# SSD head group: latent outputs read the context through its scores and a rank-two decay, instead of through context states

## What was changed

The states of the context are dropped. In their place the latent tokens read the context tokens directly: the scores of the 256 context keys against the 512 latent queries are made once for each group of 8 heads (two more `group_piece` products, copied to `cbx`), and each head multiplies them by a decay of rank two, exp(forward decay at the key) x exp(forward at the query) plus the same backward. The factors are two rows of 256 + 512 numbers for each head, made by ScalarE, written to DRAM (`cross_d`) and loaded into `xrow`; `context_decays` multiplies them on TensorE with 2 contracted rows into two PSUM banks (two products of 128 x 512 a head), `context_weights` multiplies those by `cbx` on VectorE into `Dx`, and `pair_products` takes two more key chunks of `xtok` with `Dx` where it had the two state products. The exponentials of `Cb`, GpSimd's product with C, `weighted_x`, `states` and `state_copy` go. The decays of head 0 are computed by ScalarE between its copies of the first scores, and some of `x_transposes` and `x_copies` change places. The diff is cut; lines with only ... stand for what is left out.

```diff
-        xal = nc.alloc_sbuf_tensor_at("xal", [P, 2, 2, P], F32, offset=act_hi_at + 8 * DM)
-        ssS = nc.alloc_sbuf_tensor_at("ssS", [P, 2, 2, P], F32, offset=act_hi_at + 8 * DM + 2048)
+        Dx = [sb(f"Dx{i}", [P, 2 * LAT], offset=49152 + 8 * LAT * i) for i in range(2)]
+        Dx += [nc.alloc_sbuf_tensor_at(f"Dx{i}", [P, 2 * LAT], F32, offset=zst_at + 8 * LAT * (i - 2)) for i in (2, 3)]
+        cbx = nc.alloc_sbuf_tensor_at("cbx", [P, 2 * LAT], F32, offset=zst_at + 16 * LAT)
+        xrow = nc.alloc_sbuf_tensor_at("xrow", [P, CTX + LAT], F32, offset=zst_at + 24 * LAT)
+        r_E = nc.alloc_sbuf_tensor_at("r_E", [32, 2, LAT], F32, offset=zst_at)
+        cross_d = dram("cross_d", (SSD_HEADS, 2, CTX + LAT))
-        Cb = sb("Cb", [P, 2, 2, LAT], offset=49152)
-        Cb2 = nc.alloc_sbuf_tensor_at("Cb2", [P, 2, 2, LAT], F32, offset=zst_at)
...
-                    sp.wait_ge(g_out, G_OUT0 + 32)
+                    sp.wait_ge(g_out, G_OUT0 + 96)
...
                         sp.dma_start(rows[:, h % 2], src).then_inc(rows_in[h % 2], 16)
+                        if h >= 4:
+                            sp.wait_ge(cross_mm, h - 3)
+                        sp.dma_start(xrow[32 * (h % 4):32 * (h % 4) + 2, :], cross_d[h]).then_inc(rows_in[h % 2], 16)
...
-                        pool.wait_ge(cb_exp, CB_EXP0 + h + 1)
-                        c, C = c_of(h), bct[:, 1, 0:LAT] if h < 8 else rdiag[:, 0:LAT]
...
-                        pool.tensor_tensor(c, c, C.unsqueeze(1).broadcast_to([P, 2, LAT]), ALU.mult).then_inc(cbeta_done, 1)
...
-                B, C, out = bct[:, 0], rdiag if g else bct[:, 1], bank((4, 6, 7, 0, 1, 4)[i] if g else 4 + i % 2)
+                B, C, out = bct[:, 0], rdiag if g else bct[:, 1], bank((6, 7, 0, 1, 4, 5, 6)[i] if g else (4, 5, 4, 5, 4, 5, 7)[i])
...
                 else:
-                    for c in range(2):
-                        last = pe.transpose(out[:, c * P:c * P + P], B[:, LAT + c * P:LAT + c * P + P], ident[:])
+                    last = pe.matmul(out[:], B[:, LAT + (i - 5) * P:LAT + (i - 4) * P], C[:, 0:LAT], start=True, stop=True)
...
-                    pe.wait_ge(ct_put, 2)
+                    pe.wait_ge(ct_put, 1)
+                    pe.wait_ge(cb_put, 7)
...
@@ -1138,9 +1126,28 @@
                         group_piece(0, i - 2)
                     elif m == 5:
                         group_piece(0, i + 2)
+                        if i == 3:
+                            group_piece(0, 6)
                     elif m == 6 and i == 0:
                         x_transposes(0)
+                    elif m == 7 and i >= 2:
+                        context_decays(i - 2)
                 return step
+
+            def context_decays(h):
...
+                at = 32 * (h % 4)
+                pe.wait_ge(rows_in[h % 2], ROWS_IN0 + 32 * (h // 2 + 1))
+                if h == 0:
+                    pe.wait_ge(evac, n0 + 7)
+                else:
+                    pe.wait_ge(cross_done, h)
+                if h == 8:
+                    pe.wait_ge(cb_put, 13)
+                for c in range(2):
+                    last = pe.matmul(bank(4 + c)[:], xrow[at:at + 2, c * P:c * P + P], xrow[at:at + 2, CTX:CTX + LAT],
+                                     start=True, stop=True)
+                last.then_inc(cross_mm, 1)

...
-            def states(p):
-
-                pe.wait_ge(xal_done, 2 * p + 2)
-                pe.wait_ge(cb_put, 7 if p >= 4 else 6)
-                if p:
-                    pe.wait_ge(ss_put, p)
-                for c in range(2):
-                    last = pe.matmul(bank(5)[:, 0:2 * P], Btok[:, c], xal[:, c].rearrange("t d f -> t (d f)"),
-                                     start=c == 0, stop=c == 1)
-                last.then_inc(s_mm, 1)
-
-            def state_products(p):
+                             between=between_tiles(m))
...
+            def pair_products(p, between=None):

...
-                pe.wait_ge(cbeta_done, 2 * p + 2)
-                pe.wait_ge(ss_put, p + 1)
+                pe.wait_ge(m_done, 2 * p + 2)
+                pe.wait_ge(cross_done, 2 * p + 2)
                 if p >= 2:
                     pe.wait_ge(y_put, p - 1)
-                if p == 4:
-                    pe.wait_ge(cb_put, 12)
-                for k in range(2):
+                for c in range(6):
                     for f in range(2):
-                        last = pe.matmul(y[64 * f:64 * f + 64, 0:LAT], ssS[:, p % 2, k, 64 * f:64 * f + 64], c_of(2 * p + f)[:, k],
-                                         start=k == 0, stop=False)
-                last.then_inc(cb_read, 1)
-
-            def pair_products(p, between=None):
-
-                y = slot(p % 2)
-                pe.wait_ge(m_done, 2 * p + 2)
-                for c in range(4):
-                    for f in range(2):
-                        pe.matmul(y[64 * f:64 * f + 64, 0:LAT], xtok[:, p % 2, c, 64 * f:64 * f + 64],
-                                  Dm[(2 * p + f) % 4][:, c * LAT:c * LAT + LAT], start=False, stop=c == 3)
+                        h = 2 * p + f
+                        D = Dm[h % 4][:, c * LAT:c * LAT + LAT] if c < 4 else Dx[h % 4][:, (c - 4) * LAT:(c - 3) * LAT]
+                        pe.matmul(y[64 * f:64 * f + 64, 0:LAT], xtok[:, p % 2, c, 64 * f:64 * f + 64], D, start=c == 0, stop=c == 5)
                     if between and c == 1:
                         between()
                 for c in range(2):
...
-            x_transposes(1)
-            states(0)
             for p in range(PAIRS):
-                state_products(p)
-                if p + 1 < PAIRS:
-                    states(p + 1)
-                if p == 2:
-                    group_piece(1, 5)
                 if p == 3:
-                    for i in range(5):
+                    for i in range(6):
                         group_piece(1, i)
-                pair_products(p, first_sums if p + 1 == PAIRS else None)
-                if p + 2 < PAIRS:
+                elif p + 1 < PAIRS:
+                    context_decays(2 * p + 2)
+                if p == 1:
+                    x_transposes(2)
+                if p + 1 == PAIRS:
+                    pair_products(p, first_sums)
+                elif p == 3:
+                    pair_products(p)
+                    group_piece(1, 6)
+                    context_decays(8)
+                else:
+                    pair_products(p, lambda h=2 * p + 3: context_decays(h))
+                if p == 0:
+                    x_transposes(1)
+                elif p + 2 < PAIRS:
                     x_transposes(p + 2)
+                if p == 3:
+                    context_decays(9)
...
+            chain(act.activation(r_E[:], Grow[:, :, 0:LAT], ACT.Exp), r_ald)
+            for d in range(2):
+                act.dma_start(cross_d[:, d, 0:CTX], r_al[16 * d:16 * d + 16, d, :]).then_inc(g_out, 16)
+                act.dma_start(cross_d[:, d, CTX:CTX + LAT], r_E[16 * d:16 * d + 16, d, :]).then_inc(g_out, 16)
...
-            chain(act.activation(al[:].rearrange("p d c r -> p (d c r)"), bank(7, 128), ACT.Copy), ct_put)
...
+            def group_copy(g, i):
+                if i == 0 and g:
                     act.wait_ge(m_done, 8)
-                else:
-                    act.wait_ge(g_out, G_OUT0 + 32)
-                for i in range(5):
...
-                act.wait_ge(cb_mm, 6 + g)
...
-                act.activation(Btok[:].rearrange("p c n -> p (c n)"), bank(4 if g else 5, 256), ACT.Copy).then_inc(cb_put, 1)
+                    act.wait_ge(cross_done, 8)
+                elif i == 0:
+                    act.wait_ge(g_out, G_OUT0 + 96)
+                act.wait_ge(cb_mm, 7 * g + i + 1)
+                out = cb[:, i * LAT:i * LAT + LAT] if i < 5 else cbx[:, (i - 5) * LAT:(i - 4) * LAT]
+                act.activation(out, bank((6, 7, 0, 1, 4, 5, 6)[i] if g else (4, 5, 4, 5, 4, 5, 7)[i]), ACT.Copy).then_inc(cb_put, 1)
...
-            def decays(h):
-                D, b, row = Dm[h % 4], Db[:, h % 2], rows[:, h % 2]
-                act.wait_ge(rows_in[h % 2], ROWS_IN0 + 16 * (h // 2 + 1))
-                if h >= 4:
-                    act.wait_ge(cb_read, CB_READ0 + h // 2 - 1)
-                act.activation(c_of(h), row[:, :, 0:LAT], ACT.Exp).then_inc(cb_exp, 1)
-                if h >= 4:
-                    act.wait_ge(y_mm, h // 2 - 1)
-                for c in range(6):
+            def decays_of(h, chunks):
+                D, row = Dm[h % 4], rows[:, h % 2]
+                if chunks[0] == 0:
+                    act.wait_ge(rows_in[h % 2], ROWS_IN0 + 32 * (h // 2 + 1))
+                    if h >= 4:
+                        act.wait_ge(y_mm, h // 2 - 1)
...
+            def diagonal_decays(h):
+                D, b = Dm[h % 4], Db[:, h % 2]
...
+            def decays(h):
+                decays_of(h, range(6))
+                diagonal_decays(h)
...
-            group_copies(0)
-            key_token_copy(0)
```

(154 more changed lines are left out.)

6 lines of the change are left out of this document (removed).

## The program it belongs to

```python
def gated_linear_scan(q, k, v, log_a, s0):      # chunkwise over CHUNK tokens
    g_cum = cumsum(log_a)                       # scalar decay for SSD
    rel = exp(g_cum[i] - g_cum[j])  for j <= i, else 0
    o = ((q k^T) * rel) v + (q * exp(g_cum)) s
    s = s * exp(g_last) + (k * exp(g_last - g_cum))^T v

def bidir_scan(q, k_f, k_b, v, la_f, la_b, s0_f, s0_b):
    o_f, s_f = gated_linear_scan(q, k_f, v, la_f, s0_f)
    o_b, s_b = gated_linear_scan(flip(q), flip(k_b), flip(v), flip(la_b), s0_b)
    return o_f + flip(o_b), s_f, s_b

bh, ch = B, C repeated over the 8 heads of a group
log_a = -dt * exp(a_log)
y, ss_f, ss_b = bidir_scan(ch, bh * dt[0], bh * dt[1], xh, log_a[0], log_a[1], init[2], init[3])
y = rmsnorm((y + xh * d_skip) * silu(z))        # per group
```

## Where the time went without the edit

| | |
|---|---|
| median of 3 runs | 2588.29 us (2586.61 to 2588.62) |
| profiled execution, its own time | 2587.16 us |
| its span in the trace | 2585.4 us |
| busy over the span | PE 2374.2 us (92%), DVE 1489.2 (58%), ACT 644.3 (25%), POOL 1097.4 (42%) |
| 680 to 840 us, busy | DVE 136.7 of 160 us, POOL 116.2, ACT 111.1, PE 90.8 |
| 680 to 840 us, granted TensorE clock | 0.66 to 0.83 in slices of 20 us |
| 640 to 680 us, granted TensorE clock | 0.93 and 1.00 |

### Its profile

One profiled execution on the slowest core, in us unless ns is written; L12 is line 12 of the kernel. 1 busy time (PEld: TensorE's weight loads), 2 busy tenths in 40 slices (PEclk: granted clock), 3 DMA queues, 4 the chain that ended last, 5 costly groups with the idle time before them and its releaser, 6 DMA issues.

```text
span 2585.4 us, 33059 instructions
## 1 busy us (share of the span) xinstructions
PE 2374.2 (92%) x11971; PEld 1869.7 (72%) x11971; DVE 1489.2 (58%) x2469; ACT 644.3 (25%) x1045; POOL 1097.4 (42%) x827
## 2 busy tenths in 40 slices
PE   6999999997755889999999989999998998999998
PEld 2888888886521778888888878876555456788886
DVE  3584586577589448887886736544375555211113
ACT  2202344432676131000000114224223301200001
POOL 2243343333378225544445343344311125566663
PEclk9999999998876989999999999999999998999998
DMA  6753342343431134444444322344333112333332
GB/s 235 223 179 96 96 141 85 114 169 110 149 98 55 41 51 123 112 114 114 129 114 114 95 61 96 122 133 145 99 110 98 37 58 82 87 93 98 98 94 69
DMA packets 389556, 280.35 MB, mean 108 GB/s; under 512 B 30818, under 2 KB 354844, under 8 KB 389436
## 3 DMA queue, kind: packets, MB, share of 16 engines
q1 hardware_dynamic: 333452, 201.22, 26.7%
q10 hardware_dynamic: 55984, 77.51, 8.7%
HBM read 236.91 MB, written 41.78 MB: 108 GB/s over the span
## 4 chain that ended last, share of the span: by engine, by line
PE 58%; DVE 6%; ACT 2%; issue 1%; DMA 1%; POOL 0%; DVEq 0%; ACTq 0%; SPq 0%; POOLq 0%
PE PS L857 42%; PE PS L1485 3%; PE PS L1328 3%; PE PS L1340 3%; PE PS L1437 2%; PE PS L1411 1%; PE PS L808 1%; PE PS L802 1%; PE PS L1396 1%; PE PS L866 1%; DVE xcr L2238 1%; DMA xmr<-xm_d 0%; PE PS L1283 0%; DVE hh L2798 0%; DVE hh L2796 0%
## 5 line engine op out<-in xcount | busy, mean ns | idle before, releaser
L682 POOL TENSOR_TENSOR w_hi<-w_raw,ones 128x128 fp32r<-128x128 f32 x244 | 144.8, 593 | 1291.7 <-DMA w_raw<-in_ffn_w 449.8
L685 POOL TENSOR_TENSOR w_lo<-w_raw,w_hi 128x1024 fp32r<-128x1024 f32 (+1 forms) x244 | 595.5, 2440 | 20.3
L857 PE MATMUL PS<-act_hi,w_hi 128*128 128x512 f32 (+1 forms) x1824 | 541.3, 363 | 44.4 <-DVE act_lo L2197 17.8
L857 PE MATMUL PS<-act_hi,w_lo 128*128 128x512 f32 (+1 forms) x1824 | 525.9, 354 | 0.0
L857 PE MATMUL PS<-act_lo,w_hi 128*128 128x512 f32 (+1 forms) x1824 | 522.8, 353 | 0.0
L857 PEld LDWEIGHTS PS<-act_hi,w_hi 128*128 128x128 f32 x1824 | 298.4, 193 | 95.3 <-issue 46.3
L857 PEld LDWEIGHTS PS<-act_lo,w_hi 128*128 128x128 f32 x1824 | 296.6, 192 | 48.0
L857 PEld LDWEIGHTS PS<-act_hi,w_lo 128*128 128x128 f32 x1824 | 296.5, 192 | 46.9
L2140 DVE SCALAR_TENSOR_TENSOR mf_acc<-mf_ring,cs,mf_acc 128x128 f32<-128x128 f32 x784 | 293.8, 449 | 2.0
L683 POOL TENSOR_SCALAR w_hi<-w_raw 128x896 fp32r<-128x896 f32 (+1 forms) x244 | 247.1, 1013 | 0.0
L2417 DVE SCALAR_TENSOR_TENSOR xT<-PS,modv,xT 128x512 f32<-128x512 f32 (+1 forms) x120 | 74.6, 657 | 219.1 <-PE PS L857 191.5
(11 more groups left out here) (339 smaller groups left out, 3659.3 us busy)
## 6 DMA issues: line engine op xcount, KB each, us to landing
w_raw<-in_ffn_w SPq DMA_DIRECT2D x120, 512.0 KB, 4.1
mf_ring<-in_w_mod SPq DMA_DIRECT2D x56, 512.0 KB, 3.9
w_raw<-in_a_w_in SPq DMA_DIRECT2D x44, 512.0 KB, 3.9
proj<-stage ACTq DMA_DIRECT2D x44, 384.0 KB, 3.7
w_raw<-in_b_w_up SPq DMA_DIRECT2D x32, 512.0 KB, 4.5
m_ring<-in_w_mod SPq DMA_DIRECT2D x12, 1024.0 KB, 9.3
rows<-g_d SPq DMA_DIRECT2D x16, 768.0 KB, 5.0
m_raw<-in_w_mod SPq DMA_DIRECT2D x4, 2048.0 KB, 17.4
```

What stands on the lines that cost most here:

```text
L682: pool.tensor_tensor(w_hi[:, s, 0], w_raw[:, s, 0], ones[:], ALU.mult)
L685: pool.tensor_tensor(w_lo[:, s, 0:kt], w_raw[:, s, 0:kt], w_hi[:, s, 0:kt].bitcast(F32), ALU.subtract).then_inc(w_split, 1)
L857: last = pe.matmul(to[:, c0:c1], w[:, s, k, :], x[:, k, c0:c1], start=k == 0 and w is w_hi and x is hi, stop=k == kt - 1 and w is w_lo)
```

## Timing with the edit

The edit cost 1.4% of the run time.

| | before | after |
|---|---|---|
| median | 2587.98 us (2586.61 to 2588.65, 6 runs) | 2623.35 us (2619.27 to 2626.98, 6 runs) |
| ratio, 95% interval | | 1.0137 (1.0123 to 1.0150) |
| profiled execution: its own time, span | 2587.16, 2585.4 us | 2624.14, 2622.4 us |
| busy over the span: PE, DVE, ACT, POOL | 2374.2, 1489.2, 644.3, 1097.4 us | 2419.6, 1455.1, 630.6, 1055.5 us |
| 680 to 840 us: DVE, POOL, ACT, PE busy | 136.7, 116.2, 111.1, 90.8 us | 104.3, 61.1, 89.9, 118.9 us |

Between the two profiled executions VectorE's last gate product of the FFN is 37.9 us later. Of these, 26.3 us are there when the last pair is done: 3.9 at the first latent product, 20.5 from there to the first product of the last pair, 1.9 in the last pair.

The account below looks back on a forecast made before the run. VectorE was taken to bound the SSD stage: about 9 + 35 - 18, near 25 us gained, and ScalarE's 5.56 us wait gone; with 5 to 8 us given back, about 22 us remained, so 2566 us, range 2552 to 2582.

Parts of the forecast that it names:

- VectorE as the bound of the stage: SSD stage, 680.8 to 845 us: VectorE binds, busy 136.7 of the 160 us from 680 to 840; TensorE mostly waits.
- VectorE's work was to fall by about 25 us net: VectorE, SSD stage: about 9 us of removed work plus 35 of hold-ups, minus 18 for new products, near 25 us.
- Its instructions of 0.69 us that had taken 2.7 us: VectorE, SSD stage: excesses from turns with GpSimd, about 48 us; most should go, 12 to 15 us stay.
- The new product was estimated at 1.1 us: VectorE, SSD stage: sixteen added products of 128 x 1024, estimated at 1.1 us each, 18 us.
- TensorE's rank-two products, four a pair at 1.3 us: TensorE, each pair: at 1.3 us each at the lower clock they lengthen its turn; part of 5 to 8 us.
- charged for the last pair alone: TensorE, last pair: four more matmuls behind the last weights, about 2 us.
- Tile 7 of out0 was to wait for head 0's weights: Start of the stage: tile 7 waits for head 0's weights, which can hold up VectorE; part of 5 to 8 us.
- The second group's scores were to cost about 3 us more: SSD stage: the second group's copies wait longer, by about 3 us.
- The strongest way to a slower kernel: SSD stage: TensorE's turn, about 16 us a pair, in series with VectorE's weights, out0 tail stalls: about 2597 us; slower 0.07.

## Looking back

### Why the prediction was wrong

A gain of 22 us was forecast (2566 us, range 2552 to 2582); the kernel became 35 us slower (2587.98 to 2623.35 us). The main cause of the slowdown is TensorE's turn in each pair of heads: its work from the first product with the pair's latent weights to the pair's last product. VectorE takes the pair's result in the middle of the next pair's work, so a turn that outlasts one head's work on VectorE stands in series with it. Over the first seven pairs the turns went from 42.7 to 80.4 us in sum (57.1 to 85.7 us if they are counted from the moment the weights are there, since TensorE is at other work then in pair 0 of both kernels and in pair 3 of the one before). VectorE's waits for their end, over all eight, went from 2.3 to 40.8 us. Putting the new context products ahead of the wait for the weights, and the next head's rank-two product behind the pair, with no work removed, brought the kernel from 2623.35 to 2590.41 us (ratio to the kernel before 1.0137 and 1.0012), and these waits to 8.3 us. Two things make a turn long: the order, and the granted clock, which the two-row products brought down. With these products over 128 rows, and the order left as the change has it, the kernel took 2602.20 us (ratio 1.0055). By ratios the two are worth 32 and 21 us alone and 47 us together (0.9954); the 6 us between 53 and 47 lie within the intervals of these ratios, so an overlap is not shown.

Point by point:

- The prediction took VectorE as the bound of the stage, so that only its work for each head counts. This held for the kernel before and was carried over to the kernel after, and here the prediction failed. From 680 to 840 us VectorE was busy for 136.7 us before and 104.3 us after, TensorE for 90.8 and 118.9 us: in the changed kernel neither is busy throughout, and the two wait in turn.
- VectorE's work was to fall by about 25 us net, most of it time held up by GpSimd's products with C. Right in size: from 640 us to the end of the last pair VectorE's busy time fell from 148.3 to 126.5 us, by 21.8. (Over the whole execution it fell by 34.1 us, from 1489.2 to 1455.1, but that is no measure of the change: code that it leaves alone differs too, the sums into `mf_acc` for one with 293.8 and 272.8 us.) Its instructions of 0.69 us that had taken 2.7 us still met GpSimd now and then (2.57 us for one that takes 0.42): of the 48 small additions of the 16 heads 4 took over 2 us, 14 before. The new product was estimated at 1.1 us and took 1.22.
- TensorE's rank-two products, four a pair at 1.3 us, were to lengthen its turn, and with tile 7 of out0, the second group's copies and the last pair they were charged with 5 to 8 us in all. This is the term that was mis-sized, and with it the sign. The 1.3 us was read as a time at the lower clock, but it is a mean over both levels: in the kernel before, the row of four score products (755.74 us, 5.24 us) has a granted clock of 0.51 for its first 3.4 us and 1.00 behind them. Two rank-two products took 1.98 us at the full clock and 3.75 to 3.78 at the lower one (1.9 us each, not 1.3), and one such couple stood inside every turn but two. The four products with `Dx`, 1.9 to 2.8 us a pair, were charged for the last pair alone, though they stood behind the wait in all eight. The first turn took 14.1 us. What VectorE has to do meanwhile, one head's weights, takes 5.5 to 7.5 us in six of the eight pairs; what lies over that is lost. The period of a pair, over seven, went from 20.1 us (140.8 in all) to 23.0 (161.3): these 20.5 us are the larger part of the 26.3 by which the stage ended later.
- Tile 7 of out0 was to wait for head 0's weights. The stall came otherwise. TensorE did not pause by more than 0.2 us, but the two rank-two products (5.8 us) and the lower clock after the first ended tile 7 at 689.6 us, 8.7 us later than before the change. GpSimd's mask of head 2 waits for this tile, and VectorE's weights of head 1 wait for the mask, so their last product began at 692.3 us where it began at 684.2. With these products behind the tile, on top of the two edits of order, another 0.34%, about 9 us, went away.
- The second group's scores were to cost about 3 us more. VectorE's wait for their copies went from 3.4 to 7.4 us: right in size.
- The granted clock was taken as given by the kernel before. It fell instead: 0.60 against 0.74 from 680 to 720 us. The Trainium skill, in "TensorE: Matmul & The Clock Gate", Part 1 (The HAM clock gate), says that the clock follows how busy the array has been recently. This case's trace doesn't bear that out if busy means occupied: at 680 us TensorE went on with products of 128 x 512 with no gap over 0.2 us, and they took 0.84 us instead of 0.51 after one couple of two-row products, while after the same couple over 128 rows they kept to 0.51.
- The strongest way to a slower kernel that was named, TensorE's longer turn in series with VectorE's weights together with the tail of out0, is what happened. It was priced at 2597 us, 26 us too low, and a slower kernel was given 7 in 100.

Even with all three edits of order (the context products ahead of the wait, the next rank-two product behind the pair, the first two behind tile 7) the kernel is only 0.22% faster than before, about 6 us, and not 22. VectorE's waits for ScalarE's decays (17.1 us) and GpSimd's masks (12.3 us) are then longer than those for TensorE's turn (10.6 us).

Open: 6 us of the two profiled executions' difference arise in the second layer's heads, where both kernels have the same code. The kernels with edits of order or rows show 1.5 to 6.7 us there too, with no pattern, and it was not tried further. It is also open whether the clock answers to the number of rows or to the operands' values.

### What to carry to other kernels

When work moves to an engine with idle time, look at the point where the next engine waits for it and count what lies between that engine's last input and its output; the sum of its busy time says nothing about that. Products whose inputs are ready early belong ahead of the wait for the late input, and work for the next round behind the result that another engine is waiting for: here that order was worth 32 us on the same work (2623.35 to 2590.41 us). Before counting on products with very few contracted rows, look at the clock behind them.

### What the runs showed of the hardware

- Two fp32 products of 512 columns took as long with two contracted rows as with 128 (1.98 and 1.88 us at the full clock, 3.78 and 3.73 at the lower): the time does not follow the rows.
- After a couple of two-row products the clock fell to its lower level (0.51 to 0.84 us for the same out0 products) while TensorE was at work without pause, and so it did in both kernels with edits of order that keep the couple there (0.51 to 0.84); the same couple over 128 rows left it at the full level, with and without these edits. In the stage's first 40 us the granted clock was 0.60 with two rows and 0.83 with 128, and with both edits of order 0.59 and 0.83, and 0.74 and 1.00 in the 40 us behind that.
- VectorE's product of a PSUM operand with one in SBUF (`Dx`) took 1.21 to 1.22 us in all of its 16 executions, where additions with both operands in SBUF stretched from 0.42 to 2.57 us beside GpSimd's work. The Trainium skill, in "GPSIMD Engine Reference", section 1 (Specifications), names VectorE instructions with two SBUF inputs as those that contend for the shared interface; by that, the trace agrees.
